# Attention inside the query projections, the sample as a ninth step, the residual parked in DRAM

## The diff under test

Attention now runs by head groups: group g holds the four heads of one key/value head, and a group has nine steps, eight prompt tiles and the sample. Keys are projected first (`COLS`), then values, then the four query blocks. One slot order with index s from -18 to 41 is written out on each engine: `project` does two of a block's 18 halves per slot up to s = 26, and the attention pieces of earlier steps stand between them. The first projected query block falls on s = -9 to -1. Per-head norms and rotation are made per tile and group (256 columns), all rotations on GpSimd, in four instructions. The root of the squares is taken once per block, between the exponentials. `q_piece` and `cached_piece` share PSUM bank 2 with `output`. The statistics move between the two halves of block 0. The sample's scores (`qm` with the cached keys in `xm`), softmax and output are step 8 of each group, on 128 partitions.

The output `o` lies where x was. So x is stored to a DRAM tensor `xs` tile by tile as the first FFN ends, and loaded again tile by tile once `hh`, `hl` of that tile are made; VectorE's additions in `wo_tile` wait for it. Caches are loaded per group. In `out_tile` the residual's matmuls come first. The diff, cut to its core:

```diff
+            o = sb("o", [128, KT, T], stack=s)
             sb("gap6", [128, 2 * KT * T], stack=s)
-            qkv = sb("qkv", [128, TT, QKV], stack=s)
+            kT = sb("kT", [128, NKV, T], stack=s)
+            vt = sb("vt", [128, TT, NKV * HD], stack=s)
+            qraw = sb("qraw", [128, TT + 1, NKV * HD], stack=s)
...
+        xs = nc.dram_tensor("xs", [KT, 128, T], f32, kind="Internal").ap()
...
+        STEPS = 4 * 9
+        SLOTS = STEPS + 6
...
+        PJ_BANK = [5, 6, 5, 6, 4, 0, 1, 0, 1, 5] + [n % 2 for n in range(10, 25)]
+        COLS = (1024, 1280, 0, 256, 512, 768)
...
+            qkv_pair(0)
+            for m in range(KT):
+                sp.wait_ge(free[m % 2], (A_F, B_F)[m % 2][0] + 62 + m // 2 + 1)
+                sp.dma_start(xs[m], x[:, m, :]).then_inc(xs_out, 16)
...
+            keys(0)
+            values(0)
+            qkv_pair(1)
+            qkv_pair(2)
...
+            qkv_pair(3)
+            qkv_pair(4)
+            qkv_pair(5)
+            keys(1)
+            values(1)
+            wo_pair(0, P_WO)
+            for g in (2, 3):
+                keys(g)
+                values(g)
+            sp.wait_ge(kv_out, 16 * 4)
+            sp.wait_ge(xs_out, 16 * KT)
+            for m in range(KT):
+                sp.wait_ge(h_lo, 16 + m + 1)
+                sp.dma_start(x[:, m, :], xs[m]).then_inc(x_back[m], 16)
...
+            def rotate(r):
+
+                def halves(a):
+                    return a.rearrange("p (h c d) -> p h c d", c=2, d=32)
+
+                t, dst = r % 9, qr[:, r % 2, :]
+                pool.wait_ge(nrm, r + 1)
+                if r in (9, 10):
+                    pool.wait_ge((kq_out, smp)[r - 9], 16)
+                if 2 <= r < 11:
+                    pool.wait_ge(kp_t, r - 1)
+                elif r >= 11:
+                    pool.wait_ge(qp_t, pieces_to(r - 11))
+                src = qraw[:, raw_at(r), :]
+                cos = rot[:, 0, t, :].unsqueeze(1).unsqueeze(1).to_broadcast([128, 4, 2, 32])
+                sin = rot[:, 1, t, :].unsqueeze(1).unsqueeze(1).to_broadcast([128, 4, 2, 32])
+                pool.tensor_tensor(halves(dst), halves(src), cos, mult).then_inc(rope, 1)
+                if r:
+                    pool.wait_ge(rope, 4 * r)
+                pool.tensor_tensor(halves(t1[:, :]), halves(src), sin, mult).then_inc(rope, 1)
+                pool.wait_ge(rope, 4 * r + 2)
+                for c, op in ((0, sub), (1, add)):
+                    pool.tensor_tensor(halves(dst)[:, :, c, :], halves(dst)[:, :, c, :], halves(t1[:, :])[:, :, 1 - c, :],
+                                       op).then_inc(rope, 1)
+
+            for r in range(9 + STEPS):
...
+            def take_block(b, pair, src, dst, sums):
+
+                tiles = range(2 * pair, min(2 * pair + 2, TT))
+                for t in tiles:
+                    ins = act.activation(dst(t), src[:, 256 * (t % 2):256 * (t % 2) + 256], ACT.Copy, scale=rq[:, t:t + 1])
+                if sums is not None:
+                    if sums:
+                        act.wait_ge(hs_ok, sums)
+                    for t in tiles:
+                        ins = act.activation(tmp[:, 256 * (t % 2):256 * (t % 2) + 256], src[:, 256 * (t % 2):256 * (t % 2) + 256],
+                                             ACT.Square, scale=rq[:, t:t + 1])
+                return ins
...
+            def take_pair(b, pair):
+                if pair < 4:
+                    act.wait_ge(pj_full, 4 * (b - 1) + pair + 1)
+                else:
+                    act.wait_ge(w_used, 2 * (P_QKV + b) + 2)
+                src = ps[:, PJ_BANK[5 * (b - 1) + pair], :]
+                g = b - 2
+                if b == 1:
+                    ins = take_block(b, pair, src, lambda t: vt[:, t, :], None)
+                else:
+                    if pair < 4:
+                        act.wait_ge(rope, 4 * (9 * g + 2 * pair + 2))
+                    elif g:
+                        act.wait_ge(rope, 4 * 9 * g)
+                    ins = take_block(b, pair, src, lambda t: qraw[:, raw_at(9 + 9 * g + t), :], 5 * (b - 1) + pair)
+                ins.then_inc(pj_free, 1)
...
+            def take_o(c):
+                g, n = c // 9, c % 9
+                act.wait_ge(o_full, c + 1)
+                if c == 0:
+                    act.wait_ge(xs_out, 16 * KT)
+                    act.wait_ge(h_lo, 16)
+                if n < 8:
+                    dst, src = o[:, 2 * g:2 * g + 2, 128 * n:128 * n + 128], ps[:, 2, 0:256].rearrange("p (j n) -> p j n", j=2)
+                else:
+                    dst = o[:, 2 * g:2 * g + 2, SEQ:T].rearrange("p j (b n) -> p j b n", n=NT)
+                    src = ps[:, 2, 0:128].rearrange("p (b j n) -> p j b n", j=2, n=NT)
+                act.activation(dst, src, ACT.Copy).then_inc(o_ok, 1)
...
+            for s in range(-18, SLOTS):
+                b, k = block_at(s), (s + 18) % 9
+                if 0 <= s - 2 < STEPS:
+                    take_q(s - 2)
+                if 0 <= s - 4 < STEPS:
+                    exps(s - 4)
+                if s >= 0 and b is not None and k == 8:
+                    hi(act, 0, P_QKV + b + 1)
+                if keys_at(s) is not None:
+                    take_cached(s)
+                if s >= 0 and b is not None and k == 8:
+                    take_pair(b, 3)
+                if 0 <= s - 3 < STEPS:
+                    copy_prev(s - 3)
+                if 0 <= s + 15 < 9:
+                    take_keys(s + 15)
+                if 0 <= s - 6:
+                    take_o(s - 6)
+                if s >= 0 and s % 9 == 0 and s < STEPS:
+                    roots(1 + s // 9)
+                if b is not None and k in (2, 4, 6):
+                    take_pair(b, k // 2 - 1)
+                if s < 0 and k == 7:
+                    hi(act, 0, P_QKV + b + 1)
+                if b is not None and k == 8:
+                    hi(act, 1, P_QKV + b + 1)
+                    if s < 0:
+                        take_pair(b, 3)
+                    take_pair(b, 4)
...
+            for s in range(-18, SLOTS):
+                b, k = block_at(s), (s + 18) % 9
+                early, late = 0 <= s < STEPS and k, 0 <= s < STEPS and not k
+                if s >= -9 and (b is not None or s == 27) and k in (0, 3, 5, 7):
+                    n = b - 1 if b is not None else 5
+                    if k:
+                        sums(n, (k - 3) // 2)
+                    elif s > -9:
+                        sums(n - 1, 4)
+                if 0 <= s - 5 < STEPS:
+                    denominator(s - 5)
+                if early:
+                    head_scale(9 + s)
+                if 0 <= s - 5 < STEPS:
+                    invert(s - 5)
+                if early:
+                    head_gain(9 + s)
+                if 0 <= s - 5 < STEPS:
+                    normalise(s - 5)
+                if b is not None and k == (7 if s < 0 else 8):
+                    lo(dve, 0, P_QKV + b + 1)
+                if 0 <= s - 6:
+                    mask(s - 6)
+                if 0 <= s - 3 < STEPS:
+                    merge(s - 3)
+                if b is not None and k == 8:
+                    if b >= 2 and s >= 0:
+                        sums(b - 1, 3)
+                    lo(dve, 1, P_QKV + b + 1)
+                    if s == -1:
+                        sums(b - 1, 3)
+                if late:
+                    rec(1 + s // 9)
...
+            def statistics():
+                pe.wait_ge(x_ss, 32)
+                pe.wait_ge(state_o, FI)
+                for t in range(TT):
+                    ins = pe.matmul(ps[:, 7, t:t + 1], ssum[:, TOK0[t]:TOK0[t] + 128], ones[:, 0:1], start=True, stop=True)
+                ins.then_inc(stat, 1)
+
+            token_major(P_QKV, None, first=8, between=statistics)
...
+            def project(b, u):
+
+                t, s = HALVES[b][u]
+                N = 5 * (b - 1) + t // 2
+                if u in (0, 2):
+                    pe.wait_ge(w_lo, 2 * (P_QKV + b) + s + 1)
+                if s == 0 and t % 2 == 0:
+                    if N in (4, 5, 6):
+                        pe.wait_ge(tm_free, 40 + (5, 1, 2)[N - 4])
+                    elif N >= 2:
+                        pe.wait_ge(pj_free, N - 1 if N != 9 and N != 10 and N != 11 else (3, 8, 9)[N - 9])
+                o = ps[:, PJ_BANK[N], (t % 2) * 256:(t % 2) * 256 + 256]
+                for k in range(4):
+                    for n, (a, w) in enumerate(((hh, wh), (hh, wl), (hl, wh))):
+                        ins = pe.matmul(o, a[:, 4 * s + k, TOK0[t]:TOK0[t] + 128], w[:, s, 256 * k:256 * k + 256],
+                                        start=s == 0 and k == 0 and n == 0 and t % 2 == 0,
+                                        stop=s == 1 and k == 3 and n == 2, skip_group_check=True)
+                if t == 8:
+                    ins.then_inc(w_used, 1)
+                elif s == 1 and t % 2:
+                    ins.then_inc(pj_full, 1)
...
```

(102 more changed lines are left out.)

763 lines of the change are left out of this document (321 added, 442 removed).

## What the kernel has to compute

```
q, k, v = split(rmsnorm(x) @ w_qkv);  q, k = rope(rms_norm(q, q_norm)), rope(rms_norm(k, k_norm))
logits = q . k / 8 over the own and the previous tile of 128 (prompt), or over 128 cached keys and the 8 new ones (sample)
m = max(max(logits), sink);  p = exp(logits - m);  probs = p / (sum(p) + exp(sink - m))
x = x + (probs @ v) @ w_o;  x = x + ffn(rmsnorm(x))
```

## The kernel as it stood

| | |
|---|---|
| median of 3 executions | 2851.62 us (2851.0 to 2853.29) |
| profiled execution, its span | 2852.52 us, 2850.7 us |
| mean granted TensorE clock | 0.97 |
| TensorE, VectorE, ScalarE, GpSimd busy | 96%, 53%, 27%, 6% of the span |

### One profiled run, no edit

One profiled execution on the slowest core, in us unless ns is written; L12 is line 12 of the kernel. 1 busy time (PEld: TensorE's weight loads), 2 busy tenths in 40 slices (PEclk: granted clock), 3 DMA queues, 4 the chain that ended last, 5 costly groups with the idle time before them and its releaser, 6 DMA issues.

```text
span 2850.7 us, 44037 instructions
## 1 busy us (share of the span) xinstructions
PE 2724.8 (96%) x17628; PEld 2666.9 (94%) x17628; DVE 1522.6 (53%) x2272; ACT 756.7 (27%) x1223; POOL 158.3 (6%) x109
## 2 busy tenths in 40 slices
PE   8999999999999999999989967789999999999998
PEld 8999999998999999999989955579899999999998
DVE  5226887013655555555572299923465555555546
ACT  4112224112222222222232335512322222222221
POOL 0000000010000000000030043301100000000000
PEclk9999999999999999999999978879999999999999
DMA  4111111211111111111111100011111111111112
GB/s 141 37 55 40 52 51 48 68 54 49 46 45 45 45 43 41 43 45 45 45 50 38 37 36 1 21 30 31 42 45 45 45 45 45 45 45 45 45 45 71
DMA packets 193193, 131.08 MB, mean 46 GB/s; under 512 B 5648, under 2 KB 180032, under 8 KB 193088
## 3 DMA queue, kind: packets, MB, share of 16 engines
q1 hardware_dynamic: 181680, 124.26, 14.6%
q10 hardware_dynamic: 11440, 5.79, 0.7%
HBM read 123.85 MB, written 8.15 MB: 46 GB/s over the span
## 4 chain that ended last, share of the span: by engine, by line
PE 90%; DVE 6%; ACT 2%; issue 2%; DMA 0%; DVEq 0%; POOL 0%; SPq 0%; ACTq 0%; POOLq 0%
PE ps L323 72%; PE ps L1739 12%; PE ps L891 1%; PE ps L1686 1%; ACT pr L502 1%; PE ps L1772 1%; DVE stt L657 1%; DVE sm L653 1%; DVE hl L1486 1%; PE ps L1793 1%; PE ps L908 0%; ACT sm L493 0%; DVE x L1574 0%; DVE stt L661 0%; ACT hh L1210 0%
## 5 line engine op out<-in xcount | busy, mean ns | idle before, releaser
L323 PE MATMUL ps<-hh,wh 128*128 128x384 f32 (+1 forms) x2688 | 599.3, 331 | 16.4 <-DVE hl L1486 9.2
L323 PE MATMUL ps<-hl,wh 128*128 128x384 f32 (+1 forms) x2688 | 595.2, 329 | 0.0
L323 PE MATMUL ps<-hh,wl 128*128 128x384 f32 (+1 forms) x2688 | 594.3, 329 | 0.0
L302 ACT ACTIVATE wh<-wraw 128x1024 fp32r<-128x1024 f32 x200 | 212.2, 1062 | 1153.3 <-PE ps L323 1016.1
L323 PEld LDWEIGHTS ps<-hh,wh 128*128 128x128 f32 x2688 | 459.3, 189 | 20.1 <-issue 10.8
L323 PEld LDWEIGHTS ps<-hl,wh 128*128 128x128 f32 x2688 | 461.8, 189 | 0.0
L323 PEld LDWEIGHTS ps<-hh,wl 128*128 128x128 f32 x2688 | 461.2, 188 | 0.0
L306 DVE TENSOR_TENSOR wl<-wraw,wh 128x1024 fp32r<-128x1024 f32 x200 | 247.5, 1239 | 353.6 <-ACT wh L302 353.3
L1511 DVE TENSOR_TENSOR a_sb<-ps,rbc 128x768 f32<-128x768 f32 x88 | 84.1, 956 | 529.4 <-PE ps L323 529.3
L1574 DVE TENSOR_TENSOR x<-x,ps 128x768 f32<-128x768 f32 x352 | 237.8, 717 | 100.4 <-PE ps L323 99.7
L1739 PE MATMUL ps<-wh,hh 128*128 128x256 f32 x936 | 268.2, 287 | 9.6 <-DVE x L1574 6.4
(11 more groups left out here) (231 smaller groups left out, 3005.2 us busy)
## 6 DMA issues: line engine op xcount, KB each, us to landing
wraw<-in_ffn_w_up SPq DMA_DIRECT2D x88, 512.0 KB, 3.9
wraw<-in_ffn_w_down SPq DMA_DIRECT2D x44, 512.0 KB, 3.3
wraw<-in_sgu_w_in SPq DMA_DIRECT2D x32, 512.0 KB, 4.4
wraw<-in_sgu_w_out SPq DMA_DIRECT2D x16, 512.0 KB, 3.9
wraw<-in_attn_w_qkv SPq DMA_DIRECT2D x12, 512.0 KB, 3.6
xin<-in_x_prompt SPq DMA_DIRECT2D x8, 512.0 KB, 9.6
xm<-in_x_prompt SPq DMA_DIRECT2D x8, 512.0 KB, 3.7
wraw<-in_attn_w_o SPq DMA_DIRECT2D x8, 512.0 KB, 3.9
```

Source lines behind the costliest of these rows:

```text
L302: act.activation(wh[:, s, :], wraw[:, s, :], ACT.Copy).then_inc(w_hi, 1)
L323: ins = pe.matmul(ps[:, BANK[area] + c, 0:cn], w[:, s, col:col + 128], mov[part][:, k, c0:c0 + cn], start=start and n == 0, stop=stop and ...
```

## A guess before measuring

VectorE's queue was taken to set the attention step, with TensorE waiting, partly at 1.2 GHz. Terms summed to 364.2 us against 433.6 (-69.4); with -2.15 for the residual, -71.5 in total, giving 2780 us, range 2748 to 2822.

## On the chip

Change in run time: -2.2%.

The changed kernel takes 2788.85 us in the median (three executions of 2785.18 to 2788.86; a fourth, 9177.56 us, is disturbed and left out of the ratio) against 2851.31 of before measured beside it: ratio 0.9775, 95% interval 0.9762 to 0.9787. The profiled execution took 2788.86 (span 2787.0), 63.7 less than the profiled one of before, where the forecast had 71.5.

What follows compares the result with a forecast made beforehand.

Steps and rivals of the forecast that it cites:

- block 0 and statistics; next two blocks: First projection block, 30.5 us without the 3.1 us gap; then values and first query block with nine key pieces, 61.0.
- the fill: Steps 0 to 5, before full steps: projection halves, 2.0 us of stall for the first query rotation, 24.3 us in all.
- drain and split: Six draining steps after the tail, 24 us, then the split of `o` into high and low, 3.4 us.
- up to the first projection: Mixer output: residual matmuls put first run inside TensorE's wait for the first low part, -2.15 us.
- The step with projections: Steps 6 to 26: TensorE 6.78 us with the bank handoff, VectorE 6.23; with slack 7.1 each, 149 us.
- the coupled cycle: Steps 6 to 26: loop from scores through copy, merge, mask and output to the next scores, 6.83 us a step.
- The borders: A block's last step, three times: `lo` in front of `mask` makes `output` some 2.6 us late; 5 us charged each, 15.
- The tail: Nine steps without projections (27 to 35): VectorE is the bound again, 5.6 us, with slack 6.0 each, 54 us.
- rival C: Steps 6 to 26: small waits keep TensorE at 1.2 GHz, 11.8 us a step, total 2879, slower than before; chance 0.08.
- Weights, parking and loading back at nothing: Second weight pair, storing x and reading it back charged 0; bounds 4 us for the pair, some 2 us for reading back.
- Rival B: Shared port in steps and tail: all GpSimd's 1.9 us per step blocks VectorE, total 2817; chance 0.22.
- Rival A: Better cover in steps 6 to 26: period falls to TensorE's 6.3 us and borders cost 1, total 2751; chance 0.15.

Runs made afterwards that it cites:

- experiment 1: Changed kernel with TensorE's order altered: projection half and probabilities before `q_piece`, cached-key piece behind the second half; 2760.62 us, ratio 0.968.
- experiment 2: Changed kernel with probabilities, then `q_piece`, then the cached-key piece on TensorE's queue, only in steps 27 to 37; 2775.88 us.
- experiment 3: Changed kernel with 12, in a second run 6, extra matmuls read by nobody in front of `output` in steps 27 to 40; 2785.8 and 2785.41 us.
- experiment 4, second part: Changed kernel with the first query tile's reciprocal, scaling and gain moved behind `mask` of the group's second step (groups 2 to 4); 2785.42 us.
- experiment 6: Changed kernel storing x tiles twice, 2789.75 us; changed kernel doing the sine product twice, 2790.42; kernel before with only the residual first, 2848.23.
- experiment 4: Changed kernel with `lo` behind `mask` and fourth pair later, 2779.54 us; first query norm later, 2785.42; both VectorE edits plus TensorE's `q_piece` moved later, 2750.64.
- experiment 5: Kernel with `q_piece` moved later and both VectorE border edits, 2750.64 us, given 6 extra tail matmuls: 2753.76; or second-slot `lo` behind the next step's `mask`: 2758.33.

## Review

### Why the prediction came out as it did

By the terms of the profiled execution, forecast against measured:

| term | forecast | measured |
|---|---|---|
| block 0 and statistics; next two blocks | 30.5; 61.0 | 30.6; 60.3 |
| the fill | 24.3 | 25.9 |
| steps 6 to 26 (149 + 3 + 15) | 167 | 161.8 |
| steps 27 to 35 | 54 | 65.2 |
| drain and split | 27.4 | 27.3 + 2.9 |
| up to the first projection | -2.15 | -3.5 |
| output projection and behind | 0 | -0.6 |

**The step with projections.** The sum of TensorE, 6.78 with the handoff and a share of cached pieces, was right: (5 x 6.40 + 4 x 7.15) / 9 = 6.73. The slack added to reach 7.1, taken from the steps of before, was not there: TensorE sets the undisturbed step, and the coupled cycle, put at 6.83, is no longer than 6.40. That is 21 x 0.37 = 8 us too much. That the handoff is on the path is shown by experiment 1; that the cycle stands right behind it in a plain step, too.

**The borders.** 161.8 less 21 x 6.73 leaves 20.4. A ninth step costs +1.7 a group (step 11 takes 7.52 at full clock, as the runs of experiments 2 and 3 have it, 1.12 over the plain step, step 14 takes 8.30, 1.15 over one with a cached piece, and the group's first step gives back 0.57 at its output, 6.58 in step 15, and nothing at its scores, where step 12 waits 0.41 for `mask`), 1.5 forecast. So a border costs some 5.7, against 5. The place was right, `lo` in front of `mask`, and 2.78 against 2.6; the wait for the rotation's and root's work two steps later, 1.70, and the clock that falls behind the two were in the lump sum without a working.

**The tail is the step that failed.** It said "here VectorE is the bound again" on the strength of TensorE's 3.3 "even at full clock", and left the clock out. In steps 27 and 28 the last border's waits remain (7.22 and 8.62), and in steps 29 and 32 to 34 TensorE's chain with its handoffs, most of it at 1.2 GHz, sets the step: 7.08, 9.93 (the sample's output, at the lower clock), 7.09, 8.04. Against 6.0 each that is 3.8, 1.1, 3.9 and 3.1; with 0.7 gained in steps 30 and 31 it makes the 11.3. So rival C, weighed for the middle only, came true in the tail. Experiment 2 shows that the order is enough to undo it, experiment 3 that a clock raised by added work isn't. What makes the clock fall and rise there stays open. Steps 32 to 34 of the changed kernel are one stretch at the lower clock:

```profile
1803.63:1828.69 25.06, 21.36 (x138) 15.61 (x138) 12.58 (x35) 9.86 (x39) 7.60 (x12) 0.52 0.05 11
```

TensorE is busy for 85% of it, as in the middle at 0.97, and in step 35, in the same order, the clock is full again.

That the full-clock steps take 5.99, the forecast's 6.0, is luck. VectorE is busy for 9.04 of 11.98 us in two such steps (experiment 4, second part), so it doesn't bound them; the chain of waits there goes around through `mask`, `output`, `take_o`, `q_piece`, the exponentials and `merge`. With the handoff out, steps at full clock take 4.7 (experiment 2). The drain's 24 would have held at full clock (24.2 in experiment 2); at 0.81 it took 27.3.

**The total.** The forecast was 8 us too long in the steps and 11 too short in the tail; that the total came within 9 us is in part luck. And no run has the overlap without the sample's ninth step: how the 60 us won between the first projection and `wo_tile` divide between the two isn't shown.

**The Trainium skill's rule** ("TensorE: Matmul & The Clock Gate", section "HAM oscillation — how this bites in real kernels"): repeated waits inside a matmul stream, there waits for loads, lower the clock. The trace agrees for the tail (0.69); in the middle, with 21 handoffs and seven waits of up to 2.8, it stays at 0.97.

**The other zeros and rivals.** Weights, parking and loading back at nothing: shown (experiment 6). The residual: 2.23 against 2.15; 1.5 more up to the first projection lie in the norm behind the mixer, where the stretches at 1.2 GHz fall differently (19.4 us against 20.9 before; the kernel with the residual's edit alone has 20.8, so this isn't shown to come from the edit). Rival B fails: with short rotations `normalise` is at 751 ns, near its free 690, and more GpSimd work changes no step. Rival A needed what experiment 1 does by hand. The rotation takes 1.03 + 0.76 + 2 x 0.48 = 2.7 us, not 1.9 to 2.5, which is part of the fill's 1.6.

### What to carry to other kernels

Give a moved stage its own bound in each stretch it falls into, and work out TensorE's queue there at 1.2 GHz too: where its chain at the lower clock is longer than the other engine's period, a fallen clock sets the step. A forecast that is met by a step's time isn't confirmed until the engine named is seen to be busy for it. A handoff through a shared bank (copy out, then write) belongs behind a piece of independent matmul work, which also hides what comes late at that place, as the rotation did in experiment 4. An edit that moves a wait without shortening anything can still pay, once the place that it moves to is covered.

### What the runs showed that was not expected

GpSimd's time doesn't shrink in proportion to the width: 1.54 us for 640 elements a partition, but 0.76 to 1.03 for 256 and 0.48 for 128. And one kernel can have two times some 9 us apart (experiment 5, 2750 and 2759), so a median over few executions can hide or feign a gain of that size.
